# Branch products of the first block from high and low parts

## The edit

The branch products of the first block are made by `in_parts` from high and low parts. The six pieces of branch weights of a layer join the pieces that ScalarE and VectorE split. The three branch inputs are split by new steps `("bs", i)`: ScalarE copies the high part (128 x 1024), VectorE writes the low part, in the place of the float32 value. The high parts lie in the memory of the high normed input (`a`), of the retention's transposed queries and keys (`r`) and of the convolution's result (`c`). TensorE waits for the low part of an input ahead of that branch.

```diff
@@ -152,13 +152,17 @@
 
 
 
+
+BRANCH_TURN = (2, 1, 3)
+
 LEADS1 = [("in", 0), ("in", 1)], [("dh", 0), ("dh", 1)]
 STEPS1 = (
     [s for s in boundary(("wl",), 0, *LEADS1) if s[0] != "wl"] + dense(0, 6) + [("AT", 0), ("d", 6), ("AT", 1), ("d", 7), ("S", "diff", 0), ("RT", 0), ("d", 8), ("RT", 1)]
-    + merge(attention_slots("diff")[1:], dense(9, 28)) + [("d", 28)]
+    + merge(attention_slots("diff")[1:], dense(9, 28)) + [("d", 28), ("bs", 1)]
     + merge([("RI", 0), ("RK",), ("RI", 1), ("RV", 0), ("RC",), ("RF", 0), ("RV", 1),
              ("RF2", 0), ("RF", 1)], dense(29, 34))
-    + [("br", 1, jp) for jp in range(4)] + [("br", 0, 0), ("RFT", 0), ("RF2", 1), ("br", 0, 1), ("br", 0, 2), ("RFT", 1), ("br", 0, 3)]
+    + [("br", 1, 0), ("bs", 0)] + [("br", 1, jp) for jp in range(1, 4)]
+    + [("br", 0, 0), ("RFT", 0), ("RF2", 1), ("br", 0, 1), ("br", 0, 2), ("RFT", 1), ("bs", 2), ("br", 0, 3)]
     + LAST_BRANCH + quarters(("wl",))
 )
 
@@ -361,7 +365,7 @@
                 self.last[p] = s
 
 
-        self.split = [p for p in self.pieces if p[0] not in ("br", "u")]
+        self.split = [p for p in self.pieces if p[0] != "u" and (blk == 0 or p[0] != "br")]
         self.n_split = {p: m for m, p in enumerate(self.split)}
 
 
@@ -576,7 +580,7 @@
         const = sb("const", SHARED)
         ONCE = CONSTS.shape[1] - SHARED
         SCRATCH = 23480
-        scratch = sb("scratch", SCRATCH)
+        scratch, scratch_low = sb_split("scratch", SCRATCH)
         const_1 = scratch[:, SCRATCH - ONCE:SCRATCH]
 
         def cst(name):
@@ -727,11 +731,15 @@
         rv = r.take(t=TT, n=512)
         az = r.take(t=TT, n=512)
         r = Room(scratch, SCRATCH)
+        at_a = r.at
         aqT = r.take(j=4, n=SEQ)
         akT = r.take(j=4, n=SEQ)
         rqkT = r.take(j=4, n=SEQ)
         cu = r.take(j=4, n=SEQ)
         cy = r.take(j=4, n=SEQ)
+
+        a_low, r_low, r_high, c_low, c_high = (v(scratch_low[:, at_a + 4 * SEQ * i:at_a + 4 * SEQ * (i + 1)], j=4, n=SEQ)
+                                               for i in range(5))
         rz = r.take(t=TT, n=512)
         assert r.at <= delta_from
         r = Room(scratch, SCRATCH - ONCE, attention_to + 512 + 2048 + 4096)
@@ -746,6 +754,8 @@
         r_o = rqk
         br_tmps = v(scratch[:, delta_from:delta_from + 1024], u=2, n=512), br_tmp2
         aT, rT, cT = aqT, akT, cu
+        branch_in = aT, cT, rT
+        branch_parts = (h_high[:, 0:4], a_low), (c_high, c_low), (r_high, r_low)
         a_ss = stat_all[:, 8:16]
         a_rs = stat_all[:, 16:24]
         r_ss2, r_rs2 = stat2[:, 0:8], stat2[:, 8:16]
@@ -911,6 +921,8 @@
         o_done = Signal("o_done", 4, 4)
         dn_done = Signal("dn_done", 0, 2)
         tanh_done = Signal("tanh_done", 6, 2)
+        branch_high = Signal("branch_high", 3, 0)
+        branch_low = Signal("branch_low", 3, 0)
         roped = Signal("roped", 5, 0)
         c_done = Signal("c_done", 2, 0)
         added = Signal("added", 4, 4)
@@ -1230,27 +1242,30 @@
 
             def branch(L, i, jp):
                 step = ("br", i, jp)
+                piece = ("br", i, jp // 2)
                 if L[0] == 0:
-                    if i == 1:
-                        src = cT
-                        if jp == 0:
-                            pe.wait_ge(*c_done(L, 2))
-                    else:
-                        src = aT if i == 0 else rT
-                        if jp == 0:
-                            pe.wait_ge(*drained(L, ("FT", "diff", TT - 1) if i == 0 else ("RFT", TT - 1)))
+                    if jp == 0:
+                        pe.wait_ge(*branch_low(L, BRANCH_TURN[i]))
+                    arrived(L, piece)
+                    acc = claim(L, step)
+                    w = weights_split(L, piece, 4, 512)
+                    src = branch_parts[i]
+                    for jj in range(2):
+                        c = (2 * (jp % 2) + jj) * P
+                        to = acc[:, jj * SEQ:(jj + 1) * SEQ]
+                        for k in range(4):
+                            mm = in_parts(to, both(w, k, slice(c, c + P)), both(src, k), start=(k == 0), stop=(k == 3))
                 else:
                     src = (fox_T, mla_T, dn_T)[i]
                     if jp == 0:
                         pe.wait_ge(*drained(L, (("FT", "fox", TT - 1), ("FT", "mla", TT - 1), ("DFT", TT - 1))[i]))
-                piece = ("br", i, jp // 2)
-                arrived(L, piece)
-                acc = claim(L, step)
-                w = weights(L, piece, 4, 512)
-                for jj in range(2):
-                    c = (2 * (jp % 2) + jj) * P
-                    mm = tmajor(acc[:, jj * SEQ:(jj + 1) * SEQ], lambda k: w[:, k, c:c + P],
-                                lambda k: src[:, k, :], 4)
+                    arrived(L, piece)
+                    acc = claim(L, step)
+                    w = weights(L, piece, 4, 512)
+                    for jj in range(2):
+                        c = (2 * (jp % 2) + jj) * P
+                        mm = tmajor(acc[:, jj * SEQ:(jj + 1) * SEQ], lambda k: w[:, k, c:c + P],
+                                    lambda k: src[:, k, :], 4)
                 mm.then_inc(fills(L, step), 1)
 
             def wo_quarter(L, q, i, kks):
@@ -1768,6 +1783,16 @@
             def split_hidden(L, f, j):
                 act.wait_ge(*hid_done(L, f * FT + j + 1))
                 copy(hid_high[:, j % HID], hid[:, j % HID]).then_inc(hid_hi_done.sem, 1)
+
+            def split_branch(L, i):
+                if i == 1:
+                    act.wait_ge(*c_done(L, 2))
+                elif i == 0:
+                    act.wait_ge(*filled(L, ("d", 33)))
+                    act.wait_ge(*drained(L, ("FT", "diff", TT - 1)))
+                else:
+                    act.wait_ge(*drained(L, ("RFT", TT - 1)))
+                copy(branch_parts[i][0], branch_in[i]).then_inc(branch_high.sem, 1)
 
             def split_merged(L, jp):
                 act.wait_ge(*summed(L, jp + 1))
@@ -1975,7 +2000,7 @@
                 act.wait_ge(*drained(L, step, 0))
                 act.sem_inc(drains(L, step, 1), 1)
 
-            splits = {"split": split_weights, "sh": split_weights, "hs": split_hidden, "ms": split_merged,
+            splits = {"split": split_weights, "sh": split_weights, "hs": split_hidden, "ms": split_merged, "bs": split_branch,
                       "xm": norm_high, "xu": x_times_root}
             parts1 = splits | {
                 "sq": norm_sums, "d": d1, "S": scores, "T": turned, "V": values, "FT": result, "AT": a_turned,
@@ -2109,6 +2134,10 @@
             def split_hidden(L, f, j):
                 dve.wait_ge(*hid_hi_done(L, f * FT + j + 1))
                 less_high(hid_low[:, j % HID], hid[:, j % HID], hid_high[:, j % HID]).then_inc(hid_lo_done.sem, 1)
+
+            def split_branch(L, i):
+                dve.wait_ge(*branch_high(L, BRANCH_TURN[i]))
+                less_high(branch_parts[i][1], branch_in[i], branch_parts[i][0]).then_inc(branch_low.sem, 1)
 
             def split_merged(L, jp):
                 dve.wait_ge(*m_high(L, jp + 1))
@@ -2501,7 +2530,7 @@
                 stt(xe[:, t, cols], xv[:, t, cols], x_rstd[:, t:t + 1], final_gain[:, cols],
                     ALU.mult, ALU.mult).then_inc(end_out.sem, 1)
 
-            splits = {"split": split_weights, "hs": split_hidden, "ms": split_merged}
+            splits = {"split": split_weights, "hs": split_hidden, "ms": split_merged, "bs": split_branch}
             parts1 = splits | {"sl": split_weights, "xe": x_times_gain, "xt": norm_gain, "xm": norm,
                       "rs": variance_of_x, "nl": norm_low, "xn": last_norm, "d": d1, "br": branch, "wl": wo_last,
                       "S": scores, "F": finish, "F2": finish2,
```

## The program it belongs to

```python
DM, SEQ, DEPTH = 1024, 256, 2
def hybrid_layer(x, norm_g, w_in, attn_lambda, attn_subln_g, conv_w, w_branch, w_out, layer):
    h = rms_norm(x, norm_g)
    proj = h @ w_in                     # 1024 x 8704
    (aq, ak, av, az, cx, cb, cc, cz, rq, rk, rv, rz, gates) = jnp.split(proj, split_points, axis=-1)
    ...
    a = diff_attention(...) * jax.nn.silu(az)
    c = short_conv(cx, cb, cc, conv_w) * jax.nn.silu(cz)
    r = retention(...) * jax.nn.silu(rz)
    g = jax.nn.sigmoid(gates).reshape(b, s, N_BRANCH, D_MODEL)
    branches = (a, c, r)
    merged = g[:, :, 0] * (branches[0] @ w_branch[0])
    for i in range(1, N_BRANCH):
        merged = merged + g[:, :, i] * (branches[i] @ w_branch[i])
    return x + (merged @ w_out).astype(x.dtype)
```

## Where the time went without the edit

| | |
|---|---|
| time, median of 3 runs | 2070.62 us (2069.84 to 2071.89) |
| the profiled execution's own time | 2069.9 us |
| its span in the trace | 2068.1 us |
| granted TensorE clock, mean | 0.993 |
| PE busy | 2015.6 us (97%), 15397 instructions |
| VectorE (DVE) busy | 1289.6 us (62%), 1716 instructions |
| ScalarE (ACT) busy | 878.0 us (42%), 1264 instructions |
| GpSimd (POOL) busy | 193.2 us (9%), 218 instructions |
| read from HBM | 317.01 MB, 154 GB/s over the span |
| chain that ended last | PE 93%, DVE 2%, ACT 2%, DMA 1% |

### Its profile

How to read it: one execution, slowest core, us unless ns; L and a number is a source line. 1 busy time by engine, 2 the same in 40 slices (tenths; PEclk the granted TensorE clock), 3 DMA queues, 4 the chain that set the end, 5 groups by cost and what they waited for, 6 DMA issues and landing times.

```text
span 2068.1 us, 36059 instructions
## 1 busy us (share of the span) xinstructions
PE 2015.6 (97%) x15397; PEld 1813.4 (88%) x15397; DVE 1289.6 (62%) x1716; ACT 878.0 (42%) x1264; POOL 193.2 (9%) x218
## 2 busy tenths in 40 slices
PE   6999999999999999899999999999998999999998
PEld 6999989999878889799988888888897999888887
DVE  4675364674467778753536777776778545357775
ACT  4544134443154446553422444444465543324443
POOL 0300013000100001400101000000014011110000
PEclk9999999999999999999999999999999999999999
DMA  6455445555456665333324666566654333235663
GB/s 219 161 168 163 163 153 173 164 164 163 160 156 189 196 185 161 110 103 103 112 79 138 184 186 194 170 184 190 198 160 131 103 106 111 92 122 163 189 198 133
DMA packets 347734, 320.38 MB, mean 155 GB/s; under 512 B 9931, under 2 KB 317752, under 8 KB 347576
## 3 DMA queue, kind: packets, MB, share of 16 engines
q1 hardware_dynamic: 345800, 317.60, 48.5%
q10 hardware_dynamic: 1776, 0.48, 0.1%
HBM read 317.01 MB, written 1.05 MB: 154 GB/s over the span
## 4 chain that ended last, share of the span: by engine, by line
PE 93%; DVE 2%; ACT 2%; DMA 1%; issue 1%; POOL 1%; SPq 0%; DVEq 0%; POOLq 0%; ACTq 0%
PE banks L1120 17%; PE banks L1121 16%; PE banks L1122 16%; PE banks L1184 16%; PE banks L1115 9%; PE banks L1183 7%; PE banks L1590 3%; PE banks L1141 3%; PE banks L1186 1%; ACT ring_high L1728 1%; DVE ring_low L2036 1%; PE banks L1321 1%; PE banks L1308 1%; DMA ring<-in_w_in 1%; PE banks L1656 0%
## 5 line engine op out<-in xcount | busy, mean ns | idle before, releaser
L2036 DVE TENSOR_TENSOR ring_low<-ring,ring_high 128x2048 fp32r<-128x2048 f32 x272 | 628.0, 2310 | 345.7 <-ACT ring_high L1728 344.1
L1728 ACT ACTIVATE ring_high<-ring 128x2048 fp32r<-128x2048 f32 x272 | 519.5, 1911 | 226.2 <-PE banks L1122 143.0
L1184 PE MATMUL banks<-hT_low,ring_high 128*128 128x512 f32 x1376 | 475.0, 396 | 0.0
L1120 PE MATMUL banks<-hT_low,ring_high 128*128 128x256 f32 x1344 | 390.8, 291 | 0.0
L1121 PE MATMUL banks<-hT_low,ring_high 128*128 128x256 f32 x1344 | 380.3, 283 | 0.0
L1122 PE MATMUL banks<-hT_low,ring_low 128*128 128x256 f32 x1344 | 380.1, 283 | 0.0
L1183 PE MATMUL banks<-hT_low,ring_low 128*128 128x256 f32 x1204 | 335.8, 279 | 0.0
L1184 PEld LDWEIGHTS banks<-hT_low,ring_high 128*128 128x128 f32 x1376 | 248.3, 188 | 47.9
L1728 ACT ACTIVATE scratch<-banks 128x256 f32<-128x256 f32 (+3 forms) x302 | 130.4, 449 | 315.8 <-PE banks L1141 126.8
L1120 PEld LDWEIGHTS banks<-hT_low,ring_high 128*128 128x128 f32 x1344 | 257.7, 192 | 5.2 <-issue 2.6
L1121 PEld LDWEIGHTS banks<-hT_low,ring_high 128*128 128x128 f32 x1344 | 257.8, 192 | 0.6 <-issue 0.5
(11 more groups left out here) (201 smaller groups left out, 2483.4 us busy)
## 6 DMA issues: line engine op xcount, KB each, us to landing
ring<-in_w_in SPq DMA_DIRECT2D x122, 1024.0 KB, 5.0
ring<-in_ffn_w_gu SPq DMA_DIRECT2D x176, 512.0 KB, 4.7
ring<-in_ffn_w_down SPq DMA_DIRECT2D x44, 1024.0 KB, 4.9
ring<-in_w_out SPq DMA_DIRECT2D x16, 1024.0 KB, 4.9
ring<-in_w_branch SPq DMA_DIRECT2D x12, 1024.0 KB, 4.9
ring<-in_w_br_mla SPq DMA_DIRECT2D x4, 1024.0 KB, 4.9
ring<-in_w_br_fox SPq DMA_DIRECT2D x4, 1024.0 KB, 4.9
ring<-in_w_br_dn SPq DMA_DIRECT2D x4, 1024.0 KB, 4.9
```

Of the source, the lines that this page charges most:

```text
L1120: pe.matmul(acc, lhs[0], rhs[0], start=start, stop=False)
L1184: mm = pe.matmul(acc[:, :], lhs(k)[0], h_pair[:, :, k], start=(k == 0), stop=(k == KD - 1))
L1728: return act.activation(o, i, ACT.Copy)
L2036: return dve.tensor_tensor(o, i0, i1, op)
```

## Expected

The prediction took TensorE's matrix products alone to set the time where the change acts. From 2070.6 us it took 13.8 us saved and added 1.2 us of waiting: 2058.0 us, range 2055.0 to 2063.5 us.

## Measured

Change in run time: -0.24%.

| | before | after |
|---|---|---|
| time, median | 2069.81 us (2067.97 to 2075.07, 12 runs) | 2064.77 us (2062.62 to 2068.84, 12 runs) |
| ratio to the kernel before | | 0.9976, 95% interval 0.9968 to 0.9983 |
| span of the profiled execution | 2068.1 us | 2062.3 us |
| PE busy | 2015.6 us, 15397 instructions | 2004.9 us, 15589 instructions |
| VectorE busy | 1289.6 us | 1326.4 us |

The change made the kernel faster by 5.0 us (0.24%), against a forecast of 12.6 us. The time lies above the forecast range, which ended at 2063.5 us.

The account below looks back on a forecast made before the run.

Parts of the forecast that it names:

- they fit beside the products: Branch stage: added weight and input splits fit beside the products, as ScalarE works 0.07 and VectorE 1.54 of 10 us.
- The gain in the branch stage: Branch products of both layers: 12 steps x 2 layers x 0.57 us = 13.8 us saved, all on the path.
- The wait for the retention input: Branch stage: copy out and input splits outlast one 2.88 us branch step; 0.3 to 0.8 us a layer, 1.2 in all.
- The output weights' splits: Output products after the branch stage: splits pushed later by shared high slots should still meet their use; no time added.
- The other side: Branch stage: in-order queues lay 12 new weight splits bare before their products, 50 us more, about 2107 us; slower 0.03.

## Afterwards

### Why the prediction was wrong on the size, and where the gain went

**The main cause.** The branch products gained what was forecast (13.0 us), and 8.0 us of it were lost again outside the branch stage, beginning 150 us ahead of it, among attention and dense products that the change doesn't touch. Splitting the branch weights adds six pieces a layer to the rotation of the three slots that hold the high parts. The planner (`Plan`) then moves the one irregular step of that rotation, where a slot is skipped, from the output weights to dense weight piece 9. Two weight splits, 4.49 us of VectorE in a row where there had been 2.29 us, then stand ahead of a softmax that TensorE waits for, and TensorE stands still for 2.25 us in each layer. With that irregular step alone put elsewhere, at dense piece 28, the changed kernel took 2056.8 us, 8.8 us less than the changed kernel as it is (2065.6 us on the same chip), and the ranges of the two don't touch (2056.4 to 2057.3 and 2063.3 to 2066.1 us). With the step alone moved to piece 9 in the kernel before, its float32 products kept, that kernel took 2077.9 us and not 2070.1 us. So the place of this one skip is worth 8.8 us in the changed kernel and 7.8 us in the kernel before; the change of products with the skip at piece 28 is worth 13.3 us (2070.1 to 2056.8), where 12.6 us had been forecast.

**The step that failed.** The prediction counted the added splits of weights and inputs only where they are spent, and found that "they fit beside the products". It read the ScalarE and VectorE load of the branch stage, saw the room, and took every other stage as unchanged. Its sum has no term for any other stage. It did not work out what the longer list of split pieces does to the assignment of slots for the whole layer, though `self.split`, the very line in the diff, is the input of that assignment. The missing term is 2 x 2.25 = 4.5 us of standing, plus up to three stretches at half clock, about 1.5 us each.

**The gain in the branch stage** came out as forecast. Forecast: 13.8 us saved by the products less 1.2 us of waiting, 12.6 us. Measured between the first branch product and the first output product: 42.37 to 35.92 us in layer 1 and 42.48 to 35.92 us in layer 2, 13.0 us in all. The two terms were both too small, and their errors offset each other: by the spacing of the products, 192 of them saved 15.0 us and not 13.8, and the waits for the retention input took 2.0 us and not 1.2. Two float32 records start 0.216 us apart, 0.432 us a product, and three split products start about 0.118 us apart, 0.354 us; the forecast had 0.36. (The forecast's 12 x 2 x 0.57 gives 13.7; unrounded, 192 x 0.072 us, it is 13.8.) The Trainium skill, "FP8 and Floating Point Precision", section "TensorE Precision Notes", says that a true float32 product takes four passes through the array (H\*H + H\*L + L\*H + L\*L). The trace comes near that ratio: 0.432 us is 3.7 times the 0.118 us of one fp32r product, and the changed kernel makes three of them; no run shows the passes themselves.

**The wait for the retention input** was forecast at 0.3 to 0.8 us a layer. It is 0.98 us: the high copy took 1.06 us and the low one 1.21 us (forecast 0.95 and 1.15), and VectorE came to the low one 0.8 us after ScalarE had ended the high one, at 264.87. VectorE was late because a weight split ahead of it took 3.23 us and not 2.29, while GpSimd added a branch product:

```profile
261.73 1.28 POOL L2637 TENSOR_TENSOR hT<-hT,scratch 128x512 f32<-128x512 f32 x1 [1.22 <-DVE scratch L2064]
261.94 3.23 DVE L2061 TENSOR_TENSOR ring_low<-ring,ring_high 128x2048 fp32r<-128x2048 f32 x1 [0.28 <-ACT ring_high L1743]
265.08 0.68 DVE L2064 SCALAR_TENSOR_TENSOR scratch<-gates,banks 128x512 f32<-128x512 f32 x1
```

The same split takes 3.23 us in layer 2 (542.04), again beside a GpSimd addition. That the two hold each other up is what the rows suggest; no run takes the addition away. The load that the forecast read, VectorE busy for 1.54 of 10 us, was that of 240 to 250 us; from 260 to 280 us VectorE was busy for 10.85 of 20 us before the change and 18.40 after it, so there was less room than it took. A small miss all the same, of the right mechanism.

**The output weights' splits**, pushed later by the shared slots, were forecast to be done in time. They are: behind the retention input TensorE has no wait in the rest of the branch stage nor in the output products after it (267 to 290 us).

**The half clock.** In the stretch behind the 2.25 us gap in the changed kernel's layer 1, the granted clock was 0.50 (1.2 GHz), after TensorE had stood; products start 0.213 us apart there instead of 0.12, so that 3.4 us of it cost 3.4 x (1 - 0.12 / 0.213) = 1.5 us (an estimate). That kernel's profile has three such stretches in its first 600 us that the changed kernel with the skip at piece 28 doesn't have: one behind each gap, and one at the end of layer 2 (577.6 us, behind a wait that both kernels have). With 4.5 us of standing that makes 9.0 us; in the two profiles the same 512-column product starts at 585.85 and at 577.04 us, 8.8 us apart (at 25 us the changed kernel had been 0.7 us ahead). In the kernel before with the skip at piece 9, two more half-clock stretches than before in the first 600 us, at 375.8 and 590.8 us, give 3.0 us, and two gaps 4.5 us: an estimate of 7.5 us from one profile, where the medians differ by 7.8. Which gaps have such a stretch behind them is not settled: with the same kernel the one in layer 1 had it in one profile and not in another. Whether the place of the skip brings on the stretch at the end of layer 2 is open too. The Trainium skill, "TensorE: Matmul & The Clock Gate", section "What's actually happening", calls the number of slow matmuls at the start of a kernel run-variable, as the clock's watch runs free of the kernel. That two profiles of one kernel differ behind the same gap fits with it, but no run here shows the cause.

**The other side.** The strongest rival, all twelve new weight splits laid bare for 50 us, did not come about. What did come about was a mechanism that the forecast didn't name: two splits in a row at another place. The Trainium skill, "PSUM — Partial Sum Buffer", section "Engine vs sequencer instructions", says that the queues of ScalarE and VectorE are strictly first in, first out. The traces agree: in the changed kernel the softmax's first VectorE instruction starts at 85.73 us, as the second split ends, though the score products that it reads had ended by 80.2 us.

### What to carry to other kernels

When a change adds an item to a rotation of buffers, write out the whole rotation and every engine's list of before and after and compare them, not only at the place of the change: here the two lists differ first at dense steps 6 to 8, and that difference cost about 8 us of a 13 us gain. In this kernel two splits in a row were harmless beside independent products (4.49 us of VectorE at the start of the branch stage cost 0.1 us) and dear ahead of a dependent chain with few products between its parts (2.25 us). A heuristic that scores by list steps doesn't see that difference: `Plan` ranked the dear place (6.5342) before piece 28 (6.5465), which was 8.8 us faster. So it is worth timing the two or three best places of such a ranking.

### What the runs showed of the hardware

A product of high and low parts, with a new weight load every 256 columns, starts every 0.118 us in the branch stage and every 0.120 us in the dense stage, at full clock, and three of them take 0.354 us, while a float32 product of the same size takes 0.432 us: the three-part product saves 18% of TensorE's time on it, for 1.91 us of ScalarE and 2.29 us of VectorE per 1 MB of weights. That a gap of 2.25 us is followed by 3.4 us at a granted clock of 0.50 in one execution and by full clock in another, of the same kernel, was not expected; it makes such a gap cost between 2.25 and 3.7 us. A VectorE subtraction over 128 x 2048 values took 2.29 us alone and 3.23 us beside a GpSimd addition of 1.28 us, in both layers.
